# Expert gates: two rounded parts side by side in one 256-column matmul a token, with the row one-hots made on ScalarE

### What does this kernel compute?

```python
idx = jnp.take_along_axis(cand_i, best_pos, axis=-1)   # i * 128 + j
gates = jax.nn.softmax(best_s, axis=-1)
...
u = expert_down[ib]
act = jax.nn.gelu(jnp.einsum('tkd,td->tk', u, xb).astype(f32))
vv = expert_up[ib]
return jnp.einsum('tk,tkd->td', (gb * act).astype(vv.dtype), vv)
```

### What does the change do?

The gate is kept in two parts of type float32r in place of three of bfloat16, and the parts stand side by side: one matmul of 256 columns a token gives both, and VectorE adds them with a reduction. A group is two tokens in place of four, and a block has two groups, one after each of its pieces. The one-hots over i are made by ScalarE, as Relu(1 - |iota - i|), behind its copy of a piece; those over j stay on VectorE.

```diff
-        gate_t = place("gate_t", [P, T, 3], 2048, BF16)
-        HOTS = 4
-        hot_i = place("hot_i", [P, HOTS, P], 3584, BF16)
-        hot_j = place("hot_j", [P, HOTS, 3, P], 3584 + 256 * HOTS, BF16)
-        assert 3584 + 1024 * HOTS <= X_AT
+        gate_t = place("gate_t", [P, T, 2], 2048, F32R)
+        HOTS = 2
+        hot_i = place("hot_i", [P, HOTS, P], 4096, F32R)
+        hot_j = place("hot_j", [P, HOTS, 2, P], 4096 + 512 * HOTS, F32R)
+        assert 4096 + 1536 * HOTS <= X_AT
...
+        iota_act = place("iota_act", [P, P], 4096 + 1536 * HOTS)
...
-            return HOTS * min(max(j - GATE0, 0), GROUPS)
+            return min(2 * HOTS * max(j - GATE0, 0), T)
...
+            def hot_rows(m):
+
+                if m:
+                    act.wait_ge(gmat_done, m)
+                for n in range(HOTS):
+                    t = HOTS * m + n
+                    chain.inc(nc.scalar.activation(hot_i[:, n, :], iota_act[:], ACT.Abs,
+                                                   scale=-1.0, bias=i_t[:, t:t + 1]))
+                chain.wait()
+                nc.scalar.activation(hot_i[:], hot_i[:].bitcast(F32), ACT.Relu, scale=-1.0, bias=1.0)\
+                    .then_inc(hot_i_done, 1)
+
+            def take_and_rows(r, k):
+                take_hi(r, k)
+                m = 4 * (r - ROUND0["peer_down"]) + k - 2 * GATE0 - 2
+                if 0 < m < GROUPS:
+                    hot_rows(m)
+
             def gelu_rounds(j0, r, behind=1, first=False):
 
+                take_hi = take_and_rows if behind == 1 else take_plain
...
             act.wait_ge(routed, 1)
+            hot_rows(0)
             for i in range(GATE0 // 4, 32):
...
             V.tensor_copy(gate_t[:, :, 0], ps[:, 6, 0:T]).then_inc(gate_split, 1)
-            for part in range(2):
-
-                dve.wait_ge(gate_split, 2 * part + 1)
-                V.tensor_tensor(gate_rest[:], gate_rest[:] if part else ps[:, 6, 0:T],
-                                gate_t[:, :, part], ALU.subtract).then_inc(gate_split, 1)
-                dve.wait_ge(gate_split, 2 * part + 2)
-                V.tensor_copy(gate_t[:, :, part + 1], gate_rest[:])\
-                    .then_inc(gate_split if part == 0 else routed, 1)
-                early_sums(40 + part)
+            dve.wait_ge(gate_split, 1)
+            V.tensor_tensor(gate_t[:, :, 1], ps[:, 6, 0:T], gate_t[:, :, 0].bitcast(F32),
+                            ALU.subtract).then_inc(routed, 1)
             dve.wait_ge(routed, 1)
-            early_sums(*range(42, GATE0))
+            early_sums(*range(40, GATE0))
...
             def one_hots(m):
 
                 if m:
                     dve.wait_ge(gmat_done, m)
-                chain.inc(V.tensor_tensor(
-                    hot_i[:], iota_ps.unsqueeze(1).to_broadcast([P, HOTS, P]),
-                    i_t[:, tokens_of(m)].unsqueeze(2).to_broadcast([P, HOTS, P]), ALU.is_equal))
                 for n in range(HOTS):
                     t = HOTS * m + n
                     ins = V.scalar_tensor_tensor(
-                        out=hot_j[:, n], in0=iota_ps.unsqueeze(1).to_broadcast([P, 3, P]),
+                        out=hot_j[:, n], in0=iota_ps.unsqueeze(1).to_broadcast([P, 2, P]),
                         scalar=j_t[:, t:t + 1],
-                        in1=gate_t[:, t, :].unsqueeze(2).to_broadcast([P, 3, P]),
+                        in1=gate_t[:, t, :].bitcast(F32).unsqueeze(2).to_broadcast([P, 2, P]),
                         op0=ALU.is_equal, op1=ALU.mult)
                 ins.then_inc(hot_done, 1)
...
             def gate_tokens(m):
 
                 dve.wait_ge(gmat_done, m + 1)
-                j = GATE0 + m + 1
+                j = GATE0 + m // 2 + 1
                 dve.wait_ge(free_a, 67 + j)
-                gates = ps[:, 4 + m % 2, :].rearrange("p (t j) -> p t j", j=P)
+                parts = ps[:, 4 + m % 2, :].rearrange("p (t a j) -> p t a j", t=HOTS, j=P)
+                both = parts.rearrange("p t a j -> p t j a")
+                sums = ps[:, 7, P:(1 + HOTS) * P].rearrange("p (t j) -> p t j", j=P)
+                if m:
+                    dve.wait_ge(gated_done, m)
+                chain.inc(V.tensor_reduce(sums[:, :, 0:j], both[:, :, 0:j], AX.X, ALU.add))
+                v = gm[:, j:NKEY, tokens_of(m)].rearrange("p j t -> p t j")
+                V.tensor_reduce(v, both[:, :, j:NKEY], AX.X, ALU.add)
+                chain.wait()
                 v = gm[:, 0:j, tokens_of(m)].rearrange("p j t -> p t j")
-                chain.inc(V.tensor_tensor(v, gates[:, :, 0:j], v, ALU.mult))
-                v = gm[:, j:NKEY, tokens_of(m)].rearrange("p j t -> p t j")
-                V.tensor_copy(v, gates[:, :, j:NKEY]).then_inc(gated_done, 1)
+                V.tensor_tensor(v, sums[:, :, 0:j], v, ALU.mult).then_inc(gated_done, 1)
...
             one_hots(0)
-            for m in range(GROUPS):
-                block_sums(GATE0 + m)
-                if m + 1 < GROUPS:
-                    one_hots(m + 1)
-                if m:
-                    gate_block(GATE0 + m)
-                gate_tokens(m)
-            for j in range(GATE0 + GROUPS, NKEY):
+            one_hots(1)
+            for b in range(GROUPS // 2):
+                block_sums(GATE0 + b)
+                if 2 * b + 2 < GROUPS:
+                    one_hots(2 * b + 2)
+                if b:
+                    gate_block(GATE0 + b)
+                gate_tokens(2 * b)
+                if 2 * b + 3 < GROUPS:
+                    one_hots(2 * b + 3)
+                gate_tokens(2 * b + 1)
+            for j in range(GATE0 + GROUPS // 2, NKEY):
...
-            def t_block(i, k0, bank):
+            def t_block(i, k0, bank, between=None):
 
 
                 for half in range(2):
                     k = k0 + half
+                    if half and between:
+                        between()
                     rounded(i, k)
                     for four in range(2):
                         js = range(4 * four, 4 * four + 4)
...
-            def down_blocks(i, after_block=None):
+            def down_blocks(i, gates_at=None):
                 for j in range(4):
                     pe.wait_ge(down_summed, i * 4 + (j - 3))
-                    t_block(i * 2 + (r0 + j // 2), 2 * (j % 2), j)
-                    if after_block:
-                        after_block(i, j)
+                    t_block(i * 2 + (r0 + j // 2), 2 * (j % 2), j,
+                            (lambda j=j: gates_at(i, j, 0)) if gates_at else None)
+                    if gates_at:
+                        gates_at(i, j, 1)
...
-            def gates_of(i, j):
-
-                m = i * 4 + (j - GATE0)
+            def gates_of(i, j, half):
+
+                m = i * 8 + (2 * (j - GATE0) + half)
                 pe.wait_ge(hot_done, m + 1)
+                pe.wait_ge(hot_i_done, m + 1)
                 if not isinstance(m, int) or m >= 2:
 
                     pe.wait_ge(gated_done, m - 1)
                 for n in range(HOTS):
-                    for part in range(3):
-                        ins = plain(ps[:, 4 + j % 2, n * P:(n + 1) * P], hot_i[:, n, :],
-                                    hot_j[:, n, part, :], part == 0, part == 2)
+                    ins = plain(ps[:, 4 + half, 2 * n * P:2 * (n + 1) * P], hot_i[:, n, :],
+                                hot_j[:, n].rearrange("p a j -> p (a j)"), True, True)
                 ins.then_inc(gmat_done, 1)
...
```

More of the change, by code:

```diff
@@ L233, in build @@
         hot_done, gmat_done = sem("hot_done"), sem("gmat_done")
+        hot_i_done = sem("hot_i_done")
         act_gated = sem("act_gated")
@@ L376, in build @@
         route = place("route", [P, 3, 256], R_AT + 12288)
-        gate_rest = place("gate_rest", [P, T], R_AT + 10240)
         top_ps = ps[:, 4, :].rearrange("p (n k) -> p n k", k=16)
@@ L388, in build @@
         iota_ps = ps[:, 7, 0:P]
+        iota_act = place("iota_act", [P, P], 4096 + 1536 * HOTS)
+        assert 4096 + 1536 * HOTS + 512 <= X_AT
         def tokens_of(m):
@@ L1035, in _ @@
             r0 = ROUND0["peer_down"]
+            take_plain = take_hi
+            def hot_rows(m):
[13 more added lines that the diff above has]
+                    hot_rows(m)
             def gelu_rounds(j0, r, behind=1, first=False):
+                take_hi = take_and_rows if behind == 1 else take_plain
                 for half in range(2):
@@ L1903, in _ @@
             link(V.tensor_copy(iota_ps, iota))
+            link(V.tensor_copy(iota_act[:], iota))
             V.tensor_copy(i_t[:], ps[:, 4, 0:T])
@@ L2607, in _ @@
             down_blocks(g0, gates_of)
-            with pe.Fori(g0 + 1, g0 + GROUPS // 4) as i:
+            with pe.Fori(g0 + 1, g0 + GROUPS // 8) as i:
                 down_blocks(i, gates_of)
-            with pe.Fori(g0 + GROUPS // 4, 32) as i:
+            with pe.Fori(g0 + GROUPS // 8, 32) as i:
                 down_blocks(i)
```

### What did one profiled run look like?

How to read it: one execution, slowest core, us unless ns; L and a number is a source line. 1 busy time by engine, 2 the same in 40 slices (tenths; PEclk the granted TensorE clock), 3 DMA queues, 4 the chain that set the end, 5 groups by cost and what they waited for, 6 DMA issues and landing times.

```text
span 3224.5 us, 52418 instructions
## 1 busy us (share of the span) xinstructions
PE 3199.2 (99%) x16830; PEld 2717.7 (84%) x16830; DVE 1348.7 (42%) x2345; ACT 1497.8 (46%) x2065; POOL 2862.1 (89%) x2172
## 2 busy tenths in 40 slices
PE   9999999999999999999999999999999999999999
PEld 8788888888888888888888888888888888888887
DVE  5476244434400034556523481677783222122222
ACT  5654443443433465435443445333333555555554
POOL 7887899999899997977788889888888999999999
PEclk9999999999999999999999999999999999999999
DMA  6554555555565554545456555555555655555555
GB/s 224 175 168 152 175 181 185 188 188 185 194 201 191 197 195 140 187 158 166 149 177 208 182 181 189 171 165 167 163 169 178 213 193 195 192 195 191 193 194 183
DMA packets 162013, 588.30 MB, mean 182 GB/s; under 512 B 18144, under 2 KB 18528, under 8 KB 161152
## 3 DMA queue, kind: packets, MB, share of 16 engines
q1 hardware_dynamic: 158336, 572.59, 53.5%
q10 hardware_dynamic: 3584, 14.45, 1.2%
HBM read 582.78 MB, written 4.19 MB: 182 GB/s over the span
## 4 chain that ended last, share of the span: by engine, by line
PE 91%; DVE 4%; issue 1%; POOL 1%; ACT 1%; DMA 1%; SPq 0%; POOLq 0%; ACTq 0%; DVEq 0%
PE ps L2039 28%; PE ps L2043 14%; PE ps L2115 7%; PE ps L2122 7%; PE ps L2117 7%; PE ps L2028 7%; PE ps L2030 7%; PE ps L2029 7%; PE ps L2170 4%; POOL lo L495 1%; DMA raw<-in_stream 1%; PE ps L2165 0%; ACT hi L524 0%; PE ps L2234 0%; DVE pick L1885 0%
## 5 line engine op out<-in xcount | busy, mean ns | idle before, releaser
L495 POOL TENSOR_TENSOR lo<-raw,hi 128x512 fp32r<-128x512 f32 x2168 | 2861.9, 1337 | 354.6 <-PE ps L2043 132.3
L524 ACT ACTIVATE hi<-raw 128x1024 fp32r<-128x1024 f32 x1084 | 1135.0, 1058 | 983.2 <-DMA raw<-in_stream 405.6
L2039 PE MATMUL ps<-xx,hi 128*128 128x512 f32 x4288 | 1183.9, 397 | 4.6 <-DVE xx L1104 4.3
L2039 PEld LDWEIGHTS ps<-xx,hi 128*128 128x128 f32 x4288 | 734.2, 189 | 104.3 <-DVE xx L1104 6.1
L2043 PEld LDWEIGHTS ps<-xx,lo 128*128 128x128 f32 x4288 | 659.1, 189 | 94.4 <-POOL lo L495 2.2
L2043 PE MATMUL ps<-xx,lo 128*128 128x256 f32 x4288 | 684.0, 281 | 0.9 <-POOL lo L495 0.9
L2028 PE MATMUL ps<-hi,hg_h 128*128 128x512 f32 x1024 | 398.7, 389 | 0.0
L2030 PE MATMUL ps<-hi,hg_l 128*128 128x512 f32 x1024 | 398.5, 389 | 0.0
L2029 PE MATMUL ps<-lo,hg_h 128*128 128x512 f32 x1024 | 398.4, 389 | 0.0
L2115 PE MATMUL ps<-hi,xx 128*128 128x512 f32 x608 | 241.9, 398 | 1.9 <-DVE y L1424 1.8
L2117 PE MATMUL ps<-hi,xx 128*128 128x512 f32 x608 | 237.6, 391 | 0.0
(11 more groups left out here) (332 smaller groups left out, 2832.4 us busy)
## 6 DMA issues: line engine op xcount, KB each, us to landing
raw<-in_stream SPq DMA_DIRECT2D x1084, 512.0 KB, 3.3
gbc<-in_gains ACTq DMA_DIRECT2D x3, 1024.0 KB, 5.0
hx<-in_x SPq DMA_DIRECT2D x4, 512.0 KB, 8.2
wg<-in_w_gates ACTq DMA_DIRECT2D x1, 2048.0 KB, 8.5
bias<-in_rpb ACTq DMA_DIRECT2D x1, 2048.0 KB, 8.0
spill<-hx ACTq DMA_DIRECT2D x4, 512.0 KB, 4.0
hx_end<-spill ACTq DMA_DIRECT2D x1, 2048.0 KB, 9.3
out<-hx_end SPq DMA_DIRECT2D x8, 256.0 KB, 3.5
```

The lines of the kernel that those rows point to most:

```text
L495: nc.gpsimd.tensor_tensor(lo[:, k % 2, n], raw[:, k, n], hi[:, k, n].bitcast(F32), ALU.subtract)\
L524: nc.scalar.activation(hi[:, k, :], raw[:, k, :], ACT.Copy).then_inc(hi_done, 1)
L2039: M.matmul(ps[:, b_, :], w_h, xx[:, i_].rearrange("p a t -> p (a t)"), start=first, stop=False)
```

### How fast was the old version?

| | |
|---|---|
| time, median of 3 runs | 3227.69 us (3226.58 to 3228.01) |
| the profiled execution | 3227.58 us, its span 3224.5 us |
| busy share of the span | PE 99%, PEld 84%, POOL 89%, ACT 46%, DVE 42% |
| granted TensorE clock, mean of the span | 0.998 |
| the chain that ended last | PE 91%, DVE 4%, issue, POOL, ACT and DMA 1% each |
| 2230 to 2330 us (gates are built), busy us of 100 | PE 100.00, PEld 88.36, DVE 78.83, ACT 37.48, POOL 81.33 |
| 2442 to 2498 us (no gates), busy us of 56 | PE 56.00, PEld 48.92, DVE 11.24, ACT 22.67, POOL 50.31 |

### What was expected?

While the gates are built, TensorE's matmuls were taken to set the time. A net saving of 0.16 us a block over 64 blocks gives 10 us, hence 3218 us with a small stall allowed, range 3209 to 3231.

### What happened to the run time?

The kernel needs nearly the same time, 0.49% more.

The changed kernel takes 3243.44 us (median of 4 runs, 3242.51 to 3248.52) against 3227.85 us for the kernel before, measured beside it: 0.49% slower, ratio 1.0049 with a 95% interval of 1.0036 to 1.0063. The profiled execution has a span of 3240.9 us.

The account below looks back on a forecast made before the run.

Parts of the forecast that it names:

- TensorE saves work: Gated blocks: four 256-column matmuls replace twelve, saving 0.22 us; net 0.16 us a block after the added interruption.
- VectorE stays near its old load: VectorE while gates are built: loses one-hot work, gains two reductions a token pair, stays near 5 us a block.
- The first one-hots of a block come just in time: Mid-block gates: ScalarE's row one-hots end near 2239.5, TensorE arrives at 2239.57, so almost no slack.
- A small stall on average: TensorE before each block's first gate group, in mid-block: a small average stall allowed for, given no size.
- The way to a slower end: Mid-block: ScalarE operations 0.3 us longer, TensorE waits every block, loss beats 0.16 gain, near 3237 us; slower had chance 0.18.

### Why was the prediction wrong?

It forecast 3218 us, a gain of 10 us; the kernel lost 15.6 us (3243.44 us against 3227.85). The main cause: in the middle of every block TensorE waits for ScalarE's one-hots, which stand behind the copy of a weight piece. With only that order swapped, one-hots first, the kernel took 3217.86 us instead of 3243.44. With two more short operations put on the way to the one-hots, 0.44 us a block, it took 3270.28.

- *TensorE saves work.* Right, and more than was said. The prediction took 0.47 us for four gate matmuls and 0.06 us for each of two interruptions, a net gain of 0.16 us a block. Where nothing is waited for, as in the early blocks of the run with the swapped order, a pair costs 0.23 us, as predicted, and the interruptions nothing that the chain shows: a whole block takes 6.04 us against 6.35 before, 0.31 us less.
- *VectorE stays near its old load.* Right: it fell from 78.83 to 73.20 us in 100. Busy time did not decide. What the prediction left out is that VectorE must free a PSUM bank before the middle gates. In the changed kernel this is hidden, because ScalarE is later still (by 0.4 us in the middle of the stage); with the swapped order it sets the time of the later blocks, 6.49 us each near the end, and keeps that kernel's gain to 9 us.
- *The first one-hots of a block come just in time.* This is the step that failed. The prediction counted 0.8 us for two Abs and a Relu, from the gelu's 0.27 us, so that they end 2.97 us after the block's end, and TensorE would come at 3.04, with 0.07 us to spare. The end of the copy was right (2.15 us after the block's end, 2.2 predicted), but the chain then has 0.59 us for the Abs, 0.02, 0.42 for the Relu, and 0.09 to 0.23 until the matmul starts: 1.1 to 1.3 us. So the gates start 3.3 to 3.4 us after the block's end, and TensorE stands idle before them for some 0.2 to 0.4 us. One Abs alone takes 394 ns on average, where the gelu of the same width takes 0.27 us.
- *What a row of another form hides.* The Abs reads its bias from a column of `i_t`, one value a partition; the gelu and the Relu read none. An Abs of 44 columns took 320 ns and one of 128 columns 394 ns, 0.88 ns a column, so one of 256 columns would take 507 ns, an estimate from these two; the Relu of 256 columns took 417 ns. That the bias makes the difference is not shown by a run, since the functions differ too. The Trainium skill ("ScalarE: Activation LUTs", section "What ACT_TABLE_LOAD costs") gives 280 ns + 0.833 ns an element for an activation with such a bias, 186 ns + 0.833 ns without, and an overlap of 93 ns from one to the next. By it an Abs of 128 columns takes 387 ns, two in a row 681 ns, and a Relu of 256 columns 399 ns, all estimates from the page. The traces agree: 394 ns, 0.69 us and 417 ns.
- *A small stall on average.* A late start cannot be made up here. The sum of a block waits for its last matmul, the gelu for the sum, the one-hots for the gelu and the copy, the middle gates for the one-hots, and the second half of the block for the gates. That loop took 6.70 us in one block and (2447.68 - 2029.00) / 63.5 = 6.59 us on average over the stage (from the start of the first pair of gate matmuls to that of the last, 63.5 blocks), and its length is the time of a block, whatever TensorE could do. Against the 6.04 us without a wait that is 0.55 us lost, of which the idle 18 us from 2033 to 2433 (381.99 busy of 400), over some 61 blocks, are 0.30; most of the rest is the pair of gate matmuls, which takes 0.47 to 0.50 us after a wait instead of 0.23. The prediction had no term for this second part.
- *The way to a slower end* was named rightly, ScalarE 0.3 us late in the middle of each block, and its 3237 us was near the 3243.44 measured. That is in part luck: gain and loss were both too small, 0.16 and 0.3 us a block where 0.31 and 0.55 were measured. Its chance of 0.18 was too low for a sum in which the slack was 0.07 us and the price of the new operations was borrowed from another form.

### What carries over to other kernels?

When work moves to an engine with idle time, ask where in that engine's fixed order it stands and who waits for it: ScalarE was 37% busy here, and the same operations cost 25.6 us more behind one copy than ahead of it. Follow the loop from the end of one block through every engine to the next block's end; if its length is close to the block's, each operation put into it is paid in every block. Price a new operation by a row with the same function and the same kinds of operands: the Abs with a bias from a column took 394 ns here, where the gelu of the same width without one took 0.27 us.

### What was not expected of the hardware?

A wait of TensorE costs more than the idle time that it shows. The pair of 256-column gate matmuls takes 0.23 us on the chain where nothing holds it back. Its weight loads then start under the matmuls ahead of it, which end at 2235.83 + 0.64 = 2236.47, as for the second pair of a block in the changed kernel:

```profile
2235.83 0.64 PE L2071 MATMUL ps<-xx,lo 128*128 128x256 f32 x4
2236.19 0.31 PEld L2200 LDWEIGHTS ps<-hot_j,hot_i 128*128 128x128 f32 x2
2236.30 0.40 PE L2200 MATMUL ps<-hot_j,hot_i 128*128 128x256 f32 x2
```

Where the one-hots came late, the first load starts only with the pair, both at 2239.89, and the pair takes 0.47 to 0.50 us. No idle time of the matmuls is needed for this. In the middle of the stage of the run with the swapped order (its VectorE multiplication for the PSUM bank ends at 2235.59), the load starts at 2235.70, only 0.08 us before the matmuls ahead end; no idle time is shown, and the pair takes 0.42 us on the chain:

```profile
2235.15 0.63 PE L2074 MATMUL ps<-xx,lo 128*128 128x256 f32 x4
2235.70 0.30 PEld L2203 LDWEIGHTS ps<-hot_j,hot_i 128*128 128x128 f32 x2
2235.74 0.47 PE L2203 MATMUL ps<-hot_j,hot_i 128*128 128x256 f32 x2
```

One such load takes 0.19 us, near the 0.24 us that a late pair costs more. So the likely reason is that the semaphore holds back the weight load as well, which then no longer hides behind earlier matmuls; no run separates this from other costs of a wait.

Short activations hardly get cheaper with width: in the run with two more Abs on ScalarE, those of 44 columns took 320 ns on average and those of 128 columns 394 ns.
